# Summing the squares of six norms by accumulating transfers issued by POOL, in a two-layer encoder trunk on one core

### What is the reference?

```
def rmsnorm(x, g):
    xf = x.astype(jnp.float32)
    y = xf * lax.rsqrt(jnp.mean(xf * xf, axis=-1, keepdims=True) + EPS)
    return (y * g.astype(jnp.float32)).astype(x.dtype)

for layer in range(DEPTH):                      # DEPTH = 2
    x = x + 0.5 * swiglu(rmsnorm(x, norm_g[layer, 0]), ...)
    x = x + mixer(rmsnorm(x, norm_g[layer, 1]), ...)
    x = x + 0.5 * swiglu(rmsnorm(x, norm_g[layer, 2]), ...)
```

### Which lines change?

The adds on DVE (L592) and on POOL (L1152) go. In their place POOL issues one transfer for each of the 48 chunks, from `sqtmp` into `sqacc` with `accum_op=ALU.add` (128 partitions x 2 KB, 256 KB). A transfer waits for the squares of its chunk and for the transfer before it, and counts 16 on `acc_done`. The first of each norm after the first also waits for `sqacc` to be cleared. ACT waits, before it writes `xh` and the squares of chunk `d`, until the transfer of chunk `d-2` has landed, since that one reads the same `sqtmp` buffer.

```diff
             def residual(ph, i, j, norm):
                 d = out_chunk(ph, i, j)
                 act.wait_ge(evac, ph.group(i, j) + 1 + EVAC_CREDIT)
+                act.wait_ge(acc_done, 16 * (chunk_base(norm) + d - 1))
                 settle(act)
...
             for d in range(KD):
                 act.wait_ge(evac, d + 1 + EVAC_CREDIT)
-                if d >= 2:
-                    act.wait_ge(acc_done, d - 1)
+                if d > 1:
+                    act.wait_ge(acc_done, 16 * (d - 1))
                 residual_parts(0, d, d % 2)
...
             def residual_low(norm, d, parity):
                 part_low(norm, d)
-                dve.wait_ge(sq_done, chunk_base(norm) + d + 1)
-                dve.wait_ge(acc_done, chunk_base(norm) + d)
-                dve.tensor_tensor(sqacc[:, :], sqacc[:, :], sqtmp[:, parity, :], ALU.add).then_inc(acc_done, 1)
...
             def norm_mean(norm):
 
                 pe.wait_ge(mean_of_done, 1)
-                pe.wait_ge(acc_done, chunk_base(norm) + KD)
+                pe.wait_ge(acc_done, 16 * (chunk_base(norm) + KD))
...
+            def add_squares(norm):
+                if norm:
+                    pool.wait_ge(rbc_done, 2 * norm)
+                for d in range(KD):
+                    n = chunk_base(norm) + d
+                    pool.wait_ge(sq_done, n + 1)
+                    if n:
+                        pool.wait_ge(acc_done, 16 * n)
+                    pool.dma_start(sqacc[:, :], sqtmp[:, d % 2, :], accum_op=ALU.add).then_inc(acc_done, 16)
+
             pool.wait_ge(low, LOW_CREDIT)
-            for d in range(KD):
-                pool.wait_ge(sq_done, d + 1)
-                if d:
-                    pool.wait_ge(acc_done, d)
-                pool.tensor_tensor(sqacc[:, :], sqacc[:, :], sqtmp[:, d % 2, :], ALU.add).then_inc(acc_done, 1)
+            add_squares(0)
+            add_squares(1)
             ph = by["w_in"]
...
+            for norm in (2, 3, 4):
+                add_squares(norm)
+
             def mask(p, attends):
...
                 mask(p, True)
                 low_parts(p)
+            add_squares(5)
```

### Where does the old version spend its time?

The page is one execution under the profiler, slowest core; times in us unless marked ns, Lnnn a source line. Parts: engine busy times, 40 slices in busy tenths (PEclk is TensorE's granted clock), DMA queues, the critical chain, the costliest instruction groups (busy, mean ns, idle before and its releaser), DMA issues.

```text
span 1909.3 us, 23383 instructions
## 1 busy us (share of the span) xinstructions
PE 1887.2 (99%) x8579; PEld 1537.3 (81%) x8579; DVE 921.8 (48%) x1166; ACT 647.1 (34%) x859; POOL 79.7 (4%) x63
## 2 busy tenths in 40 slices
PE   6999999999999999999999999999999999999999
PEld 5888888878688888888888888888777788888887
DVE  6444444366555444433544443336776654444321
ACT  4333332233243333322333232225656533333221
POOL 2000000012300000000000000001111000000000
PEclk9999999999999999999999999999999999999999
DMA  6333333243033333333233334323222133333331
GB/s 174 92 98 99 99 105 101 81 133 92 30 91 97 99 97 91 113 97 97 78 99 99 97 91 120 91 83 94 64 82 83 55 100 93 94 99 103 112 107 52
DMA packets 349165, 180.34 MB, mean 94 GB/s; under 512 B 12922, under 2 KB 347525, under 8 KB 349126
## 3 DMA queue, kind: packets, MB, share of 16 engines
q1 hardware_dynamic: 333504, 169.89, 30.6%
q10 hardware_dynamic: 15622, 9.93, 2.0%
HBM read 177.70 MB, written 3.93 MB: 95 GB/s over the span
## 4 chain that ended last, share of the span: by engine, by line
PE 98%; DVE 1%; DMA 0%; ACT 0%; issue 0%; ACTq 0%
PE bank L832 31%; PE bank L836 30%; PE bank L835 30%; PE bank L957 1%; PE bank L1138 1%; PE bank L1122 1%; PE bank L970 1%; PE bank L948 1%; DVE xl L584 0%; DMA vrow<-in_v_params 0%; PE bank L978 0%; PE bank L1110 0%; PE bank L937 0%; PE bank L885 0%; PE bank L1088 0%; PE bank L922 0%
## 5 line engine op out<-in xcount | busy, mean ns | idle before, releaser
L295 DVE TENSOR_TENSOR wl<-raw,wh 128x1024 fp32r<-128x1024 f32 (+1 forms) x296 | 393.4, 1329 | 685.5 <-ACT wh L288 684.1
L832 PE MATMUL bank<-xh,wh 128*128 128x512 f32 x1728 | 682.6, 395 | 6.7 <-DVE xl L584 6.7
L835 PE MATMUL bank<-xl,wh 128*128 128x512 f32 x1728 | 674.0, 390 | 0.0
L836 PE MATMUL bank<-xh,wl 128*128 128x512 f32 x1728 | 673.5, 390 | 0.0
L288 ACT ACTIVATE wh<-raw 128x1024 fp32r<-128x1024 f32 (+1 forms) x296 | 333.7, 1127 | 515.4 <-PE bank L836 515.0
L832 PEld LDWEIGHTS bank<-xh,wh 128*128 128x128 f32 x1728 | 324.8, 188 | 85.9 <-issue 12.9
L836 PEld LDWEIGHTS bank<-xh,wl 128*128 128x128 f32 x1728 | 325.0, 188 | 68.6
L835 PEld LDWEIGHTS bank<-xl,wh 128*128 128x128 f32 x1728 | 325.1, 188 | 66.4 <-issue 1.4
L832 PE MATMUL bank<-hh,wh 128*128 128x512 f32 x704 | 274.9, 391 | 0.0
L836 PE MATMUL bank<-hh,wl 128*128 128x512 f32 x704 | 274.0, 389 | 0.0
L835 PE MATMUL bank<-hl,wh 128*128 128x512 f32 x704 | 273.9, 389 | 0.0
(11 more groups left out here) (144 smaller groups left out, 1023.4 us busy)
## 6 DMA issues: line engine op xcount, KB each, us to landing
raw<-in_ffn_w_gate SPq DMA_DIRECT2D x88, 512.0 KB, 3.8
raw<-in_ffn_w_up SPq DMA_DIRECT2D x88, 512.0 KB, 3.9
raw<-in_ffn_w_down SPq DMA_DIRECT2D x64, 704.0 KB, 4.5
raw<-in_w_qkv SPq DMA_DIRECT2D x24, 512.0 KB, 3.8
raw<-in_w_in_ab SPq DMA_DIRECT2D x16, 512.0 KB, 3.9
raw<-in_w_out_ab SPq DMA_DIRECT2D x8, 512.0 KB, 3.6
raw<-in_w_o SPq DMA_DIRECT2D x8, 512.0 KB, 3.6
braw<-bias_by_column ACTq DMA_DIRECT2D x16, 192.0 KB, 3.8
```

Of the source, the lines that this page charges most:

```text
L295: dve.tensor_tensor(wl[w][:, 0:ph.kt, :], raw[r][:, 0:ph.kt, :], wh[w][:, 0:ph.kt, :].bitcast(F32), ALU.subtract).then_inc(low, 1)
L832: pe.matmul(out, wh[w][:, k, :], hi[:, at, :], start=start, stop=False)
L835: pe.matmul(out, wh[w][:, k, :], lo[:, at, :], start=False, stop=False)
L836: return pe.matmul(out, wl[w][:, k, :], hi[:, at, :], start=False, stop=stop)
```

### What were the times without the change?

| | before |
|---|---|
| time, median of 2 runs | 1911.78 us (1911.01 and 1912.54) |
| span of the profiled execution | 1909.3 us |
| PE busy | 1887.2 us (99%) |
| DVE busy | 921.8 us (48%) |
| ACT busy | 647.1 us (34%) |
| POOL busy | 79.7 us (4%) |
| chain that ended last | PE 98%, DVE 1% |
| 16 DMA engines, two queues | 30.6% and 2.0% |

### What did the forecast say?

PE, busy for 99% of the span, was taken to bound the kernel. 1911.8 us plus 20 us at the first norm and 5 us at the other five summed to 1937 us; the forecast was 1936 us, range 1918 to 1962 us.

### What happened to the run time?

New time over old: 1.0171, so slower.

The changed kernel takes 1944.3 us (median of 1942.5 and 1946.1), 32.5 us more than before: 1.0171 times as long, with a 95% interval of 1.0152 to 1.0190.

The account below looks back on a forecast made before the run.

Parts of the forecast that it names:

- The chain of eight: First norm: eight transfers in series at 4.8 us each run from 12.5 to 50.9 us, and PE loses 20 us.
- The price of one: One accumulating 256 KB transfer, from the squares to the semaphore, takes 4.8 us, within bounds of 3 and 6.
- the sum: Cost of one 256 KB transfer: 3.8 us for moving bytes plus about 1 us for POOL and semaphores, 4.8 us.
- The adds on POOL before: First norm of the kernel before: adds took about 1.35 us each, and the mean's matmul ran at 31.1 us.
- ACT's wait for the transfer two chunks back: First norm: this wait delays `xh` as well, but lies within the same series of transfers; no separate cost.
- The adds that leave DVE: The 40 adds are off PE's chain of waits, so their removal is worth nothing measurable.
- The last transfer of each of the other five norms: Norms 1 to 5: only this transfer is exposed; at 4.8 us each norm loses about 1 us, 5 us in all.
- the 3.9 us of slack: Before the change, squares ready at 1543.05 us and mean at 1546.99 us: the time a last transfer has.
- the chunks come at least 5.4 us apart: Norms 1 to 5: with this spacing the transfers keep up, leaving only the last one exposed.

### Why the prediction came out as it did

**The main cause of the measured 32.5 us is that the eight accumulating transfers of the first norm form a chain in which each waits for the one before, and PE, which works in order, stands behind the chain.** Changing only this norm's adds to transfers cost 21.9 us. Putting only this norm's adds back on POOL brought the changed kernel from 1944.3 to 1922.6 us. The other 10 us lie at the means of the second norm (7 us in the profile) and, in some executions, of the third (5 to 6 us).

- *The chain of eight would take from 12.5 to 50.9 us, at 4.8 us a transfer, and PE would lose 20 us.* Right: it ran from 12.9 to 50.8 us, at 4.7 us each, and the matmul of the mean moved from 31.1 to 50.8 us. The price of one was right only as an average, and in part by luck. It had been put together as 3.8 us for moving bytes and 1 us for POOL and the semaphores. A transfer with no other traffic comes every 3.8 us in all, of which 3.3 us pass from issue to landing and some 0.5 us until POOL issues the next; half the bytes save only 0.6 us. What brought the average to 4.7 us is a term that the sum did not have: beside weight loads and bias transfers one came every 4.4 to 6.1 us. With the bias transfers moved away the mean ran at 46.5 us. The adds on POOL before, put at about 1.35 us each, took 1.3 to 2.1 us; nothing in the sum hangs on it.
- *ACT's wait for the transfer two chunks back lies within the same chain.* Right: with eight buffers for the squares and no such wait the kernel still took 1943.4 us; PE's waits for `xl` became one wait of 25.6 us for the transfers.
- *The adds that leave DVE are worth nothing.* Nothing contradicts it: DVE has 29 us less to do, and with the first norm's adds back on POOL and the mixer loads moved behind the second norm's mean, the fastest of ten executions took 1911.5 us, as before.
- *The last transfer of each of the other five norms would cost 1 us.* This step failed in its distribution, and its total of 5 us was met by luck. In the changed kernel's profile three of the five lost nothing, and their last transfers landed 3.3 us after the issue, within the 3.9 us of slack; a fourth lost 0.4 us. The second norm lost 7 us: its last transfer was issued amid seven loads for the mixer and took 8.5 us, PE waited 4.9 us, and the low clock behind it cost 2.0 us. Moving those loads behind the mean took that wait away.
- *In those five norms the chunks come at least 5.4 us apart, so the transfers keep up.* The rows do not bear that out. In the third norm of the kernel before, the squares of the fifth chunk start 3.2 us behind those of the fourth:

```profile
545.00 0.62 ACT L337 ACTIVATE sqtmp<-x 128x512 f32<-128x512 f32 x1
...
548.15 0.62 ACT L337 ACTIVATE sqtmp<-x 128x512 f32<-128x512 f32 x1
```

There the fourth transfer took 4.1 to 5.0 us to land, the chain falls behind, and the transfers after it go out close to weight loads and land late as well. In the changed kernel's profile the chain caught up; in four other profiled runs, with part of the change undone or other transfers moved, it did not, and the mean waited 3.6 to 3.9 us. The last norm has the same short gap, but there the fourth transfer landed after 3.3 us, and no mean waited. No run moved the weight loads, so their part in this is read from rows and not tested.

- *The clock was not priced.* While PE was starved the granted clock stood at 1.2 GHz, and stayed there for 5.5 us after the first norm's mean had begun and for 4 us after the second's. That added 2.7 us and 2.0 us. With another 2.0 us later in the kernel, 1.6 us of it at the low clock, this is most of what separates the measured 1944 us from the predicted 1936 us; the wait itself in the second norm, 5.0 us of delay, happened to come to as much as the 1 us that was laid on each of five norms.

The Trainium skill, in "DMA: Bandwidth & Descriptors", section "Anatomy of one DMA — SWDGE (gpsimd) path", puts a transfer issued by POOL at about 2.0 us plus the bytes over 436 GB/s. By that 256 KB would take 2.6 us and 128 KB 2.3 us (estimates). The traces show 3.3 and 2.7 us from issue to landing. Drawn on to no bytes these leave 2.1 us (an estimate), so the fixed part agrees; the slope is twice the page's, and there the measurement decides.

### What carries over to other kernels?

A transfer that takes over an engine's add may be free in engine time and still expensive, because its price is latency: here 3.8 us at best against 0.68 us on DVE or 1.3 to 2.1 us on POOL, and still 3.2 us for half the bytes. Ask of each place whether the sums come one after another without other work between them (then the latency multiplies), and what else is moving when the last one is issued. Where the data arrive 12 to 15 us apart, as in the long phases here, the same transfer cost next to nothing in two norms, and 7 us in the one whose last transfer met seven other loads.

### What did the runs show of the hardware?

- An accumulating SBUF-to-SBUF transfer of 256 KB occupied POOL for 0.86 us and came every 3.8 us in a dependent chain; 128 KB came every 3.2 us.
- Beside other traffic the landing grew from 3.3 us to 8.5 us, with the DMA engines' share at 1.05, which is full, over the 13 us around it. POOL's memset of 2.25 us beside the transfer was not the reason: with the loads moved away and the memset left, PE did not wait.
- In the five profiles with 256 KB transfers in the third and the last norm, one issued within 0.6 us of a weight load of 512 KB (third norm) landed after 4.3 to 5.6 us, and one issued 1.8 us or more from any (last norm) after 3.3 to 3.4 us. That is not all of it: the fourth of the third norm took 4.1 to 5.0 us with the nearest weight load issued 2 us before.
- A wait of PE cost more than its own length: after the one of 4.9 us in the second norm the granted clock stood at 1.2 GHz for another 4 us, and the matmuls took 0.63 us instead of 0.39 us.

The Trainium skill, in the same page's "Rules for kernel authors", says that an accumulating transfer reads its destination and writes it later, so that one into the same bytes must wait for the semaphore of the one before. No run here issued two at once, into the same sums or into separate ones, so whether a chain split over two sums would end earlier is not shown.
